# Output and value projections as seven half-size block products instead of eight, in a two-layer hybrid trunk

**Trace summary.** The page is one execution under the profiler, slowest core; times in us unless marked ns, Lnnn a source line. Parts: engine busy times, 40 slices in busy tenths (PEclk is TensorE's granted clock), DMA queues, the critical chain, the costliest instruction groups (busy, mean ns, idle before and its releaser), DMA issues.

```text
span 2661.2 us, 26434 instructions
## 1 busy us (share of the span) xinstructions
PE 2497.2 (94%) x10224; PEld 1318.4 (50%) x10224; DVE 863.1 (32%) x1547; ACT 552.9 (21%) x1098; POOL 235.8 (9%) x185
## 2 busy tenths in 40 slices
PE   7999899997999999978899799989999989999997
PEld 3444446543444444444874586454555434544443
DVE  2244511114333233345543563053102133333233
ACT  1121300211111111133221322074002111111112
POOL 0004200001000000002541353000000010000000
PEclk9999899998999999989999899989999989999998
DMA  5210204212999999830001001002131159999995
GB/s 213 95 64 32 111 0 158 80 47 96 422 419 411 418 418 417 363 127 32 1 33 63 32 2 64 32 0 111 73 117 64 34 230 417 420 416 413 417 418 207
DMA packets 35708, 498.09 MB, mean 187 GB/s; under 512 B 3888, under 2 KB 3888, under 8 KB 5808
## 3 DMA queue, kind: packets, MB, share of 16 engines
q1 hardware_dynamic: 34944, 494.40, 45.4%
q0 software_dynamic: 688, 2.62, 0.2%
HBM read 494.91 MB, written 2.10 MB: 187 GB/s over the span
## 4 chain that ended last, share of the span: by engine, by line
PE 89%; DVE 5%; ACT 3%; POOL 1%; issue 1%; DMA 0%; PEldq 0%; DVEq 0%; PEld 0%; ACTq 0%; POOLq 0%
PE bank L905 17%; PE bank L666 10%; PE bank L924 9%; PE bank L1993 8%; PE bank L1445 6%; PE bank L851 5%; PE bank L2077 5%; PE bank L444 4%; PE bank L2003 3%; PE bank L939 2%; PE bank L940 2%; PE bank L429 2%; PE bank L470 2%; PE bank L1497 2%; PE bank L2170 1%
## 5 line engine op out<-in xcount | busy, mean ns | idle before, releaser
L905 PE MATMUL bank<-weights,arena 128*64 128x512 f32 x2048 | 445.0, 592 | 1.6 <-DVE arena L952 1.6
L905 PEld LDWEIGHTS bank<-weights,arena 128*64 128x64 f32 x2048 | 146.1, 137 | 294.1 <-issue 292.0
L666 PE MATMUL bank<-weights,arena 128*128 128x512 f32 x640 | 276.1, 593 | 3.4 <-ACT arena L541 1.4
L924 PE MATMUL bank<-weights,arena 128*64 128x512 f32 x1024 | 233.4, 598 | 0.0
L1993 PE MATMUL bank<-arena,weights 128*128 128x512 f32 x512 | 225.5, 596 | 0.8 <-DVE arena L2499 0.8
L666 PEld LDWEIGHTS bank<-weights,arena 128*128 128x128 f32 x640 | 121.3, 190 | 155.8 <-issue 150.2
L971 DVE TENSOR_TENSOR h<-h,bank 128x512 f32<-128x512 f32 x256 | 174.8, 688 | 62.2 <-PE bank L940 58.2
L1445 PE MATMUL bank<-arena,weights 128*128 128x512 f32 x384 | 167.2, 593 | 1.2 <-DVE arena L342 1.2
L1993 PEld LDWEIGHTS bank<-arena,weights 128*128 128x128 f32 x512 | 96.1, 191 | 114.5 <-issue 113.4
L960 DVE TENSOR_TENSOR arena<-arena,bank 128x512 f32<-128x512 f32 x32 | 22.0, 688 | 375.2 <-PE bank L905 375.2
L924 PEld LDWEIGHTS bank<-weights,arena 128*64 128x64 f32 x1024 | 67.8, 136 | 127.2 <-issue 127.2
(11 more groups left out here) (374 smaller groups left out, 3030.4 us busy)
## 6 DMA issues: line engine op xcount, KB each, us to landing
weights<-in_moe_w_gate SPq DMA_DIRECT2D x64, 2048.0 KB, 12.6
weights<-in_moe_w_up SPq DMA_DIRECT2D x64, 2048.0 KB, 16.4
weights<-in_moe_w_down SPq DMA_DIRECT2D x64, 2048.0 KB, 11.1
weights<-in_od_w_in SPq DMA_DIRECT2D x11, 2048.0 KB, 8.6
weights<-in_ev_w_in SPq DMA_DIRECT2D x8, 2048.0 KB, 18.3
weights<-in_xa_wk SPq DMA_DIRECT2D x4, 2048.0 KB, 9.7
weights<-in_xa_wq SPq DMA_DIRECT2D x4, 2048.0 KB, 12.4
weights<-in_xa_wv SPq DMA_DIRECT2D x4, 2048.0 KB, 15.7
```

The lines of the kernel that those rows point to most:

```text
L666: mm = pe.matmul(bank, t[:, i * P:(i + 1) * P], w[:, c % 4, n * 512:(n + 1) * 512], start=c == 0, stop=c == len(tiles) - 1)
L905: mm = pe.matmul(bank[e * CAP:(e + 1) * CAP, :], self.xsT[:, c, e * CAP:(e + 1) * CAP], wt[:, c, :], start=c == 0, stop=c == KD - 1)
L924: mm = pe.matmul(k.banks[4 + n][e * CAP:(e + 1) * CAP, :], self.hT[:, m, e * CAP:(e + 1) * CAP], wt[:, m, n * 512:(n + 1) * 512], start=m ...
```

**Old kernel.**

- time before, median of 3 runs: 2663.81 us (2662.78 to 2664.4)
- profiled execution, its own time: 2663.11 us
- its span: 2661.2 us
- mean granted TensorE clock: 0.972
- TensorE busy (PE): 2497.2 us, 94%
- VectorE busy (DVE): 863.1 us, 32%
- ScalarE busy (ACT): 552.9 us, 21%
- GpSimd busy (POOL): 235.8 us, 9%
- share of PE in the chain that ended last: 89%

**Computes.**

```python
def memory_cross_attention(h, memn, wq, wk, wv, wo):
    ...
    q = (h @ wq).reshape(bsz, length, XA_HEADS, XA_HEAD_DIM)
    k = (memn @ wk).reshape(bsz, m, XA_HEADS, XA_HEAD_DIM)
    v = (memn @ wv).reshape(bsz, m, XA_HEADS, XA_HEAD_DIM)
    s = jnp.einsum('blhd,bmhd->bhlm', q, k).astype(jnp.float32) * XA_HEAD_DIM ** -0.5
    p = jax.nn.softmax(s, axis=-1).astype(v.dtype)
    o = jnp.einsum('bhlm,bmhd->blhd', p, v).reshape(bsz, length, D_MODEL)
    return o @ wo
...
def reference(x, mem, ...):
    memn = rmsnorm(mem, mem_norm)
    h = x
    for layer in range(DEPTH):
        ...
        if layer % 2 == 0:
            mix = even_mixer(u, ...)
        else:
            mix = odd_mixer(u, ...) 
        h = h + mix.astype(h.dtype)
        h = h + memory_cross_attention(rmsnorm(h, norm_xa[layer]), memn, ...)
        h = h + hierarchical_moe(rmsnorm(h, norm_ffn[layer]), ...)
    return rmsnorm(h, final_norm)
```

**Modification.** Each of the six products is split in 2 x 2 blocks: rows of the left side in halves `r`, the inner dimension in halves `c`, columns of the right side in halves of 512. Seven block products with sums of blocks as operands replace the eight plain ones (the form with four sums on each side). The sums of operands and the distribution of the results are tensor_tensor operations on VectorE. Half of the sums are made in place, in the tiles and in the weight slots. `third_sums` is called earlier in the stage, `second_sums` at the start of the projection's VectorE part. The values' banks move from ring A (ScalarE) to ring R (VectorE). The two mixers' own weight rings, which had a set of semaphores each, use one set with offsets for the second (`free0`, `full0`). In the diff, empty lines are dropped.

```diff
...
+class RowProducts:
+    JOBS = 14
+    def __init__(self, k, a, tiles, second, third, held):
+        self.k, self.a, self.tiles, self.half, self.q = k, a, tiles, tiles // 2, tiles // 4
+        self.second = second.rearrange("p (k n) -> p k n", k=self.half)
+        self.third = third.rearrange("p (k t) -> p k t", k=self.half)
+        self.held = held
+        self.sums, self.s0 = k.reserve("operand_sums", 4 * self.q + 4)
+        self.kept, self.kept0 = k.reserve("products_kept", 2)
+        self.added, self.added0 = k.reserve("products_added", 6)
+        q = self.q
+        self.t3, self.t2, self.s3, self.s1, self.s2, self.t1, self.s4, self.t4 = (
+            self.s0 + n for n in (q, 2 * q, 2 * q + 1, 2 * q + 2, 2 * q + 3, 3 * q + 3, 3 * q + 4, 4 * q + 4))
+    def left(self, r, c):
+        return self.a[:, c * self.half:(c + 1) * self.half, r * 256:(r + 1) * 256]
+    def right(self, r, n, j, count=1):
+        t = r * self.half + j
+        w = self.blocks[t // 4][0].rearrange("p (k n) -> p k n", k=4)
+        return w[:, t % 4:t % 4 + count, n * 512:(n + 1) * 512]
+    def pe(self, pe, between=None):
+        k = self.k
+        self.blocks = [k.W.take() for _ in range(self.q)]
+        for _, full, got in self.blocks:
+            pe.wait_ge(full, got)
+        def product(left, right):
+            for a in range(2):
+                bank, free = k.R.fill()
+                pe.wait_ge(k.R.free, free)
+                for j in range(self.half):
+                    mm = pe.matmul(bank, left[:, j, a * P:(a + 1) * P], right(j), start=j == 0,
+                                   stop=j == self.half - 1)
+                    if j == 0:
+                        k.W.first(mm)
+                mm.then_inc(k.R.full, 1)
+        at = lambda r, n: lambda j: self.right(r, n, j)[:, 0, :]
+        product(self.left(0, 0), at(0, 0))
+        product(self.left(0, 1), at(1, 0))
+        pe.wait_ge(self.sums, self.s2)
+        product(self.left(0, 0), lambda j: self.second[:, j, :])
+        if between:
+            between(pe)
+        pe.wait_ge(self.sums, self.t1)
+        product(self.left(1, 0), at(0, 0))
+        product(self.third, at(0, 1))
+        pe.wait_ge(self.sums, self.s4)
+        product(self.left(0, 1), at(1, 1))
+        pe.wait_ge(self.sums, self.t4)
+        product(self.left(1, 1), at(1, 0))
+        k.W.owed += len(self.blocks)
+    def third_sums(self, dve):
+        for _, full, got in self.blocks:
+            dve.wait_ge(full, got)
+        for p in range(self.q):
+            b12 = self.right(0, 1, 2 * p, 2)
+            dve.tensor_tensor(b12, self.right(1, 1, 2 * p, 2), b12, ALU.subtract).then_inc(self.sums, 1)
+    def second_sums(self, dve):
+        for p in range(self.q):
+            dve.wait_ge(self.sums, self.s0 + p + 1)
+            dve.tensor_tensor(self.second[:, 2 * p:2 * p + 2, :], self.right(0, 1, 2 * p, 2),
+                              self.right(0, 0, 2 * p, 2), ALU.add).then_inc(self.sums, 1)
+    def dve(self, dve, between=None):
+        k = self.k
+        h = lambda i, n: k.h[:, i, n * 512:(n + 1) * 512]
+        self.second_sums(dve)
+        dve.wait_ge(k.R.free, k.R.stored(k.R.emptied))
+        dve.tensor_tensor(self.third, self.left(0, 0), self.left(1, 0), ALU.subtract).then_inc(self.sums, 1)
+        dve.tensor_tensor(self.left(1, 0), self.left(1, 0), self.left(1, 1), ALU.add).then_inc(self.sums, 1)
+        for a in range(2):
+            bank, full = k.R.empty()
+            dve.wait_ge(k.R.full, full)
+            dve.tensor_copy(self.held[a], bank).then_inc(self.kept, 1)
+            dve.tensor_tensor(h(a, 0), h(a, 0), bank, ALU.add).then_inc(k.R.free, 1)
+        dve.wait_ge(self.sums, self.s1)
+        dve.tensor_tensor(self.left(0, 0), self.left(1, 0), self.left(0, 0), ALU.subtract).then_inc(self.sums, 1)
+        for p in range(self.q):
+            dve.tensor_tensor(self.right(0, 0, 2 * p, 2), self.right(1, 1, 2 * p, 2),
+                              self.second[:, 2 * p:2 * p + 2, :], ALU.subtract).then_inc(self.sums, 1)
+        dve.wait_ge(k.R.free, k.R.stored(k.R.emptied))
+        for a in range(2):
+            bank, full = k.R.empty()
+            dve.wait_ge(k.R.full, full)
+            dve.tensor_tensor(h(a, 0), h(a, 0), bank, ALU.add).then_inc(k.R.free, 1)
+        dve.wait_ge(self.sums, self.s2)
+        dve.tensor_tensor(self.left(0, 1), self.left(0, 1), self.left(0, 0), ALU.subtract).then_inc(self.sums, 1)
+        for p in range(self.q):
+            b21 = self.right(1, 0, 2 * p, 2)
+            dve.tensor_tensor(b21, b21, self.second[:, 2 * p:2 * p + 2, :], ALU.subtract).then_inc(self.sums, 1)
+        dve.wait_ge(self.kept, self.kept0 + 2)
+        for a in range(2):
+            bank, full = k.R.empty()
+            dve.wait_ge(k.R.full, full)
+            dve.tensor_tensor(self.held[a], self.held[a], bank, ALU.add).then_inc(k.R.free, 1)
+        dve.wait_ge(k.R.free, k.R.stored(k.R.emptied))
+        for r, n in ((1, 1), (0, 1), (1, 0)):
+            for a in range(2):
+                x = h(2 * r + a, n)
+                dve.tensor_tensor(x, x, self.held[a], ALU.add).then_inc(self.added, 1)
+        if between:
+            between(dve)
+        dve.wait_ge(self.added, self.added0 + 6)
+        for parts in (((1, 1), (0, 1)), ((1, 1), (1, 0)), ((0, 1),), ((1, 0),)):
+            dve.wait_ge(k.R.free, k.R.stored(k.R.emptied))
+            for a in range(2):
+                bank, full = k.R.empty()
+                dve.wait_ge(k.R.full, full)
+                for r, n in parts:
+                    x = h(2 * r + a, n)
+                    ins = dve.tensor_tensor(x, x, bank, ALU.add)
+                ins.then_inc(k.R.free, 1)
+class ValueProducts:
+    JOBS = 7
+    def __init__(self, k, memT, v, at):
+        self.k, self.memT, self.v = k, memT, v
+        self.second = at(18432, 2048, k=4)
+        self.s3, self.s4, self.s2 = at(512, 512, k=4), at(1024, 512, k=4), at(20480, 512, k=4)
+        self.held = at(0, 512)
+        self.sums, self.s0 = k.reserve("value_sums", 12)
+        self.kept, self.kept0 = k.reserve("value_kept", 1)
+    def left(self, r, c):
+        return self.memT[:, 4 * c:4 * c + 4, r * P:(r + 1) * P]
+    def right(self, r, n, j=0, count=4):
+        w = self.blocks[n][0].rearrange("p (k n) -> p k n", k=KD)
+        return w[:, 4 * r + j:4 * r + j + count, :]
+    def pe(self, pe):
+        k = self.k
+        def product(left, right):
+            bank, free = k.R.fill()
+            pe.wait_ge(k.R.free, free)
+            for j in range(4):
+                mm = pe.matmul(bank, left[:, j, :], right[:, j, :], start=j == 0, stop=j == 3)
+                k.W.first(mm)
+            mm.then_inc(k.R.full, 1)
+        product(self.left(0, 0), self.right(0, 0))
+        pe.wait_ge(self.sums, self.s0 + 6)
+        product(self.s2, self.second)
+        pe.wait_ge(self.sums, self.s0 + 10)
+        product(self.left(1, 0), self.right(0, 0))
+        product(self.s3, self.right(0, 1))
+        product(self.left(0, 1), self.right(1, 0))
+        product(self.s4, self.right(1, 1))
+        pe.wait_ge(self.sums, self.s0 + 12)
+        product(self.left(1, 1), self.right(1, 0))
+        k.W.owed += 2
+    def dve_early(self, dve, kT_done):
+        for _, full, got in self.blocks:
+            dve.wait_ge(full, got)
+        def step(dst, x, y, op):
+            dve.tensor_tensor(dst, x, y, op).then_inc(self.sums, 1)
+        for p in (0, 2):
+            step(self.right(0, 1, p, 2), self.right(1, 1, p, 2), self.right(0, 1, p, 2), ALU.subtract)
+        for n, p in enumerate((0, 2)):
+            dve.wait_ge(self.sums, self.s0 + n + 1)
+            step(self.second[:, p:p + 2, :], self.right(0, 1, p, 2), self.right(0, 0, p, 2), ALU.add)
+        dve.wait_ge(*kT_done)
+        step(self.left(1, 0), self.left(1, 0), self.left(1, 1), ALU.add)
+        dve.wait_ge(self.sums, self.s0 + 5)
+        step(self.s2, self.left(1, 0), self.left(0, 0), ALU.subtract)
+    def dve(self, dve):
+        k, v = self.k, self.v
+        def full():
+            bank, n = k.R.empty()
+            dve.wait_ge(k.R.full, n)
+            return bank
+        dve.wait_ge(self.sums, self.s0 + 6)
+        dve.tensor_tensor(self.s3, self.left(1, 1), self.s2, ALU.subtract).then_inc(self.sums, 1)
+        dve.tensor_tensor(self.s4, self.left(0, 1), self.s2, ALU.subtract).then_inc(self.sums, 1)
+        def free(ins):
+            ins.then_inc(k.R.free, 1)
+            dve.wait_ge(k.R.free, k.R.stored(k.R.emptied))
+        dve.wait_ge(k.R.free, k.R.stored(k.R.emptied))
+        bank = full()
+        dve.tensor_copy(self.held, bank)
+        free(dve.tensor_copy(v[:, 0, 0:512], bank))
+        for p in (0, 2):
+            dve.tensor_tensor(self.right(0, 0, p, 2), self.right(1, 1, p, 2), self.second[:, p:p + 2, :],
+                              ALU.subtract).then_inc(self.sums, 1)
+        free(dve.tensor_tensor(self.held, self.held, full(), ALU.add))
```

(127 more changed lines are left out.)

4 lines of the change are left out of this document (removed).

**Estimate beforehand.** TensorE was taken to bound the kernel where the change acts. 41.4 us of removed matmuls - 7.6 (mixers) - 4 (values) - 1 (Even scan) = 28.8 us, with handshakes 28.3: 2635.5 us, range 2629 to 2646.

**Effect.** New time over old: 0.990, so faster.

The changed kernel takes 2636.93 us (median of 4 runs, 2636.05 to 2637.5) against 2664.11 us before (4 runs, 2662.78 to 2665.02): 27.2 us less, a ratio of 0.990 with a 95% interval of 0.9888 to 0.9912. The profiled executions have spans of 2661.2 us before and 2634.8 us after, so the traces hold 26.4 us of it.

What follows compares the result with a forecast made beforehand.

Steps and rivals of the forecast that it cites:

- 48 matmul calls less on TensorE: In all six projections: seven products instead of eight remove calls of 0.863 us each, 41.4 us in all, every one on the path.
- What the mixers give back: Mixers' output projections: VectorE adds six kept tiles before the memory norm, so TensorE waits 3.8 us longer, 7.6 us for both.
- the clock only as a risk: Longer pauses lower TensorE's clock, beside sums at GpSimd-contended speed that products wait for: 2670 us; chance of slower 0.03.
- The values: Attentions' values: sums and copies after the last normalisation end after the first two products, a stall near 2 us, 4 for both.
- The third sums in the Even scan: Even scan: three sums beside GpSimd, most of 8 us falling into VectorE's slack, 1 us charged.
- The expert stages: Expert stages after the attentions: they should just start earlier; no cost was charged.
- the shared semaphores cost nothing: Mixers' weight rings: sharing one set of semaphores costs nothing.

**Why the prediction was right.**

The forecast was 2635.5 us with a range of 2629 to 2646 and 0.94 on faster; the measured time is 2636.93 us, 27.2 us under the kernel before where 28.3 were forecast.

*Main cause: 48 matmul calls less on TensorE.* The forecast took 0.863 us for a call and 41.4 us for all, every one on the path. This is the main cause of the measured outcome. With the output projections of the attentions alone put back to eight products, the kernel took 2648.26 us, and each attention took 7.1 and 6.8 us longer to its first expert pair, the full price of its 8 calls; with those of the mixers alone put back it took 2646.52 us, and the two projections took 4.87 and 6.65 us longer; and the changed kernel's run of 112 records takes 48.32 us where 128 took 55.21.

*What the mixers give back: forecast 7.6 us, measured 9.2.* The step was that VectorE adds six kept tiles into `h` before the norm of the memory rows, and TensorE waits for it. The mechanism is shown: with only those additions moved behind the norm, the kernel took 2629.70 us, 7.2 us less, and the Odd mixer's pause fell from 9.35 to 5.83 us. The size was missed in one part. TensorE's pause grew by 3.65 us in the Odd mixer (5.70 to 9.35 us), as forecast, but by 5.42 us in the Even one (4.04 to 9.46 us), because besides the additions the 16 transposes behind them now ran at the lower clock (1.2 GHz, 3.66 us) and not at the upper one (2.4 GHz, 1.97 us). The forecast named the clock only as a risk, on the way to a slower kernel, and had no term for it in the sum. 10.36 us of matmuls less 4.87 gained is 5.5, and less 6.65 is 3.7: 9.2 us.

*The values: forecast 2 us of wait each, measured 2.3, and a loss behind them that was not forecast.* TensorE waited 1.5 us before the third product, for VectorE's softmax, sums and copies, and about 0.8 us is spread over the later products and the first turned weights. 3.45 us of matmuls became 1.15 us in each attention. In the whole time even that is not seen: the kernel before with the values and the shared semaphores alone changed measured 2662.32 us against 2663.87, ratio 0.9997 with an interval of 0.9989 to 1.0006, and against 2662.86 with the semaphores alone; the changed kernel with the values alone put back measured 2636.49 us against 2636.93. Where it goes stands with the expert stages, below.

*The third sums in the Even scan: forecast 1 us, measured none.* These are sums of weight blocks that VectorE now makes during the scan of the Even mixer, for its output. They took 8.56 us beside GpSimd, 2.85 us each as the kernel before had suggested, and all of it fell into VectorE's idle time: the output projection starts at 321.01 us against 321.05.

*The expert stages were to "just start earlier".* Their middle does: 470.56 us on both sides. Their start does not quite. From the start of the attention's output to the first pair of experts 5.96 and 6.06 us were gained of 6.90. These 1.8 us were not in the forecast. The granted clock of the last 37 us of that stretch was 0.68 where it had been 0.77, and what brings this is the form of the values, seven products. All ten such stretches of the five kernels that have them were at 0.68; of the six stretches of the three kernels with plain values, five were at 0.77 and one at 0.72. With the values alone put back in the changed kernel the stretches took 85.20 and 84.74 us instead of 85.66 and 85.59; with them alone in the kernel before, 92.32 and 92.54 us instead of 91.62 and 91.65. With the output projection in its plain form and the values as seven products the clock was 0.68 too. So each attention's values saved 1.15 us in their place and lost 0.5 to 0.9 us here. By what way they act on the clock that much later was not settled.

*Two accidents that cancel.* In the chain before the change, TensorE's sequencer stood still for 3.81 us behind the first expert stage, at the branch on the number of expert passes; in the chain of the changed kernel this pause is gone there and appears at the end of the second stage. The chain of the changed kernel:

```profile
2615.83 0.16 PEldq L982
2615.99 0.06 issue
2616.06 0.06 issue
2616.12 3.79 PEldq L983
2619.91 0.06 issue
2619.97 0.09 PEldq L2855
2620.07 1.16 ACT arena L1497 x2
```

It costs 2.6 us at the end. In its place 3.06 us are won between the two layers: 1.5 without the pause (from the start of the last expert run to the Odd mixer's first matmul 34.11 us instead of 35.60) and 1.6 in the Odd mixer, where one block of 16 transposes took 1.97 us instead of 3.63. Together: 41.4 - 9.2 - 4.6 - 1.8 + 3.1 - 2.6 = 26.3 us of the 26.4 between the spans.

The kernels with plain mixers and with plain attention outputs have the pause at neither place, and their last stretch is 2.5 us shorter for the same work; that accounts for the 2.0 and 2.4 us by which they were under what was expected of them. Why the pause moves was not tried. Each kernel was profiled once, so it is not shown either whether its place goes with the kernel or with the execution. Against the forecast's sum of 28.8 us: 1.6 less for the mixers, 0.6 less for the values, 1.8 less for the starts of the experts, 1.0 more for the Even scan and 0.5 more for these accidents make the 26.3. So the forecast was near with a term missing, the clock, and in part by luck: the five misses come to 5.5 us in size and to 2.5 us in sum. What made it hold is that each is small beside the 41.4.

That the shared semaphores cost nothing is borne out: alone they measured 2662.86 us against 2663.87, ratio 0.9999 (0.9990 to 1.0008), and no stretch of the trace changed by more than 0.2 us.

**What to carry to other kernels.**

A matrix product in seven block products instead of eight pays on a TensorE-bound stretch by the calls that it leaves out, if the adding engine is idle there and each sum is ready before its product: the attention's output kept all 6.9 us. Look at what waits for that engine next: six additions placed before a small norm in each mixer cost 7.2 us in all, and behind it they cost nothing. A small product whose sums must wait for a softmax (here four calls) was not worth the trouble: it kept 1.15 us of 3.45 in its place and lost 0.5 to 0.9 us of that in a later stretch, at a lower clock. That loss shows only when the same stretch is compared in all kernels.

**What the runs showed of the hardware that was not expected.**

- The granted clock of thin stretches came out differently in kernels that do the same work there. 16 transposes of 128x128 took 1.97 us before the change and 3.66 us after it in the Even mixer; with the additions moved behind the norm, and so with TensorE idle for 2.21 us before them instead of 5.82 (2.09 in the kernel before), they still took 3.10 us, and in the Odd mixer of the kernel before they took 3.63 us behind 2.1 us of idle time. So the length of the idle time alone does not decide it. In the Odd mixer another 16, far from any edit, took 3.63 us before the change and 1.97 us after it, on the timelines of PE before and after:

```profile
1257.21 3.63 PE L2048 MATMUL bank<-consts,arena 128*128 128x128 f32 x16 [2.55 <-DVE arena L2415]
...
1243.68 1.97 PE L2239 MATMUL bank<-consts,arena 128*128 128x128 f32 x16 [1.89 <-DVE arena L2607]
```

  The Trainium skill, page "TensorE: Matmul & The Clock Gate", section "What's actually happening", says that the number of matmuls at the lower clock depends on the gate's phase and varies from run to run; the trace agrees in so far as the level here changes where the work does not. Such a stretch came out up to 1.7 us different here, and none of the rows of before said which way.
- It is not chance everywhere. Before the first expert pairs the granted clock was 0.68 in all ten stretches that follow values made as seven products, and 0.72 to 0.77 in the six that follow plain ones, though 48 to 55 us of the same unbroken matmuls lie between. How the values act over that distance was not settled.
- A pause of 3.4 to 3.8 us of TensorE's sequencer at a branch stood in the chain behind the first expert stage (three kernels), behind the second (three) or nowhere (two), with the same work around it; one execution of each kernel was profiled. Sums of parts measured in separate kernels are therefore only good to about 2.5 us here, and single stretches of the traces decide better.
